# Buffers of the output matrix, order of the expert choice, and order of loads and splits at the first gather

### What is the reference?

```python
g = jax.nn.sigmoid(gates.reshape(B, S, N_BRANCH, D_MODEL))
merged = jnp.sum(g * up, axis=2)
m = merged @ w_out                                # 1024 x 1024
x = layer_norm(ALPHA * x + m, ln1_g, ln1_b)
...
logits = x2 @ w_router + b_router                 # 512 x 32
top_v, top_i = lax.top_k(logits, TOP_K)           # 4 of 32
gates = jax.nn.softmax(top_v, axis=-1)
...
h = xb @ w_gu[e] + b_gu[e]                        # for each expert's tokens
act = (upv + 1.0) * (gate * jax.nn.sigmoid(SWIGLU_ALPHA * gate))
y = act @ w_dn[e] + b_dn[e]
x = layer_norm(ALPHA * x + sum_of_gated_y, ln2_g, ln2_b)
```

### What was edited?

There are four parts.

1. Split buffers of W_OUT: chunks 26 to 29 take buffers 0, 2, 3, 1 instead of 0, 1, 2, 3. W_OUT+1 is split right behind W_OUT+0, once chunk 24 is used up; on ScalarE W_OUT+2 is split behind the last tile but one of merged_hi.
2. Three of VectorE's w_lo subtractions for expert 0 (chunks 0 to 2), which stood among the gate weights right behind row_ix, come after them and behind a new semaphore, gather_begun, that GpSimd raises once it has issued expert 0's gather.
3. The raw loads of chunks 8 to 11 of expert 0 wait until the gather of expert 0 has landed; the loads of expert 1 stand behind them in the same queue.
4. The one-hot choice and its sum (chosen, hits) are computed for the first three token tiles before the last tile's logits are waited for, then for the last tile, instead of for all four at the end. The difference for the softmax follows behind both.

```diff
--- before.py
+++ after.py
@@ -56,7 +56,21 @@
 
 def mix_slot(c):
 
-    return c % 2 if c < W_OUT + 2 else c - W_OUT
+    return c % 2 if c < W_OUT else (0, 2, 3, 1)[c - W_OUT]
+
+
+def mix_free(c):
+
+    return c - 1 if c <= W_OUT else (W_OUT - 1, W_OUT - 1, W_OUT)[c - W_OUT - 1]
+
+
+def mix_next(kind, n, c):
+
+    if kind == "up" and n == KT - 1:
+        return ()
+    if c is None:
+        return ()
+    return (W_OUT, W_OUT + 1) if c + 2 == W_OUT else (c + 2,)
 
 
 def by_tokens(mt):
@@ -292,7 +306,7 @@
                              "counted", "route_ready"))
         dve_step, act_step, bias_step = sem("dve_step"), sem("act_step"), sem("bias_step")
         extra_in, extra_step, extra_ready = sem("extra_in"), sem("extra_step"), sem("extra_ready")
-        end_step, slot_ready = sem("end_step"), sem("slot_ready")
+        end_step, slot_ready, gather_begun = sem("end_step"), sem("slot_ready"), sem("gather_begun")
 
         experts_done, end_var, end_std, end_ready = (sem(n) for n in ("experts_done", "end_var", "end_std", "end_ready"))
 
@@ -485,9 +499,9 @@
             bias_rows(first, gate_of=0)
             sp.wait_ge(x1_out, 16 * TT)
             sp.wait_ge(x1T_read, 2 * TT)
+            sp.wait_ge(logit_done, 2)
+            sp.wait_ge(first.gathered, 16)
             for c in (8, 9, 10, 11):
-                if c == 10:
-                    sp.wait_ge(logit_done, 2)
                 sp.dma_start(raw[c][:, :], wexp[c * P:(c + 1) * P, :]).then_inc(first.raw_in[c], 16)
             for j in range(CPE):
                 if j in (4, 5):
@@ -722,13 +736,14 @@
                 if t >= 2:
                     pe.wait_ge(sum_read, 2 * t + half - 3)
                 for n in (2 * half, 2 * half + 1):
+                    s = mix_slot(W_OUT + n)
                     if t == 0:
                         weights(W_OUT + n)
                     for k in range(4):
                         kk = n % 2 * 4 + k
                         pe.wait_ge(merged_lo_ready, kk + 1)
                         last = split3(b[:, :], merged_hi[:, kk, t * P:(t + 1) * P], merged_lo[:, kk, t * P:(t + 1) * P],
-                                      w_hi[n][:, k * 512:(k + 1) * 512], w_lo[n][:, k * 512:(k + 1) * 512],
+                                      w_hi[s][:, k * 512:(k + 1) * 512], w_lo[s][:, k * 512:(k + 1) * 512],
                                       kk == 0, kk == KT - 1)
                 if t == TT - 1 and half == 1:
                     last.then_inc(used, 4)
@@ -768,7 +783,7 @@
             x1_transposes(TT - 1)
             router(TT - 1)
 
-            pe.wait_ge(hits_ready, 1)
+            pe.wait_ge(hits_ready, 2)
             for t in range(TT):
                 for a in range(t + 1):
                     last = pe.matmul(bank[5][:, t * E:(t + 1) * E], before if a == t else ones_b, hits[:, a, :],
@@ -947,14 +962,13 @@
 
                 act_e.wait_ge(mix_in[c % RAW_MIX], 16 * (c // RAW_MIX + 1))
                 if c >= 2:
-                    act_e.wait_ge(used, min(c - 1, W_UP[-1]))
+                    act_e.wait_ge(used, mix_free(c))
                 n = D if c == 0 else CW
                 A(w_hi[mix_slot(c)][:, 0:n], raw[c % RAW_MIX][:, 0:n], ACT.Copy).then_inc(m_hi, 1)
 
             def after(kind, n):
-                c = freed(kind, n)
-                if c is not None and c + 2 < N_MIX:
-                    high(c + 2)
+                for c in mix_next(kind, n, freed(kind, n)):
+                    high(c)
 
             def copy_out(mt):
 
@@ -1081,8 +1095,9 @@
                 else:
                     act_e.wait_ge(merged_ready, n + 1)
                     A(merged_hi[:, n, :], mix_acc[n % 2][:, :], ACT.Copy).then_inc(merged_hi_ready, 1)
+                    if n == KT - 2:
+                        high(W_OUT + 2)
                 after(kind, n)
-            high(W_OUT + 2)
             high(W_OUT + 3)
 
             def place_high(e, j):
@@ -1221,9 +1236,8 @@
                     .then_inc(m_lo, 1)
 
             def after(kind, n):
-                c = freed(kind, n)
-                if c is not None and c + 2 < N_MIX and c + 2 not in POOL_MIX:
-                    low(c + 2)
+                for c in mix_next(kind, n, freed(kind, n)):
+                    low(c)
 
             def blocks(x, size):
                 return x[:, :].rearrange("p (n s) -> p n s", s=size)
@@ -1406,14 +1420,14 @@
                     link(dve.max(top_v[:, t, :], logits[:, t, :]))
                 for t in range(tiles.start, tiles.stop):
                     link(dve.max_index(top_i[:, t, :], top_v[:, t, :], logits[:, t, :]))
+                link(dve.tensor_copy(ix_f[:, tiles, :], top_i[:, tiles, 0:TOPK]))
+                link(TTO(chosen[:, tiles, :, :], iota[:, 0:E].unsqueeze(1).unsqueeze(1).to_broadcast([P, n, TOPK, E]),
+                         ix_f[:, tiles, :].unsqueeze(3).to_broadcast([P, n, TOPK, E]), ALU.is_equal))
+                with nc.allow_low_precision(reason="sums of zeros and at most one one"):
+                    dve.tensor_reduce(hits[:, tiles, :], chosen[:, tiles, :, :].rearrange("p t k e -> p t e k"), AX.X, ALU.add)\
+                       .then_inc(hits_ready, 1)
             TTO(exp4[:, :, :], top_v[:, :, 0:TOPK], top_v[:, :, 0:1].to_broadcast([P, TT, TOPK]), ALU.subtract)\
                 .then_inc(top_ready, 1)
-            link(dve.tensor_copy(ix_f[:, :, :], top_i[:, :, 0:TOPK]))
-            link(TTO(chosen[:, :, :, :], iota[:, 0:E].unsqueeze(1).unsqueeze(1).to_broadcast([P, TT, TOPK, E]),
-                     ix_f[:, :, :].unsqueeze(3).to_broadcast([P, TT, TOPK, E]), ALU.is_equal))
-            with nc.allow_low_precision(reason="sums of zeros and at most one one"):
-                dve.tensor_reduce(hits[:, :, :], chosen[:, :, :, :].rearrange("p t k e -> p t e k"), AX.X, ALU.add)\
-                   .then_inc(hits_ready, 1)
             rows = row_id.rearrange("p (k t) -> p t k", t=TT).unsqueeze(3).to_broadcast([P, TT, TOPK, E])
             TTO(row_of[:, :, :, :], chosen[:, :, :, :], rows, ALU.mult)
 
@@ -1444,19 +1458,20 @@
             link(STT(pair_ix[:, :], bank[6][:, 0:P], -1.0, unused[:, :], ALU.add, ALU.add))
             TS(row_ix[:, :], pair_ix[:, :], 2, None, ALU.logical_shift_right).then_inc(route_ready, 1)
 
-            place_low(0, 0)
             dve.wait_ge(gate_exp, 1)
             link(dve.tensor_reduce(exp_sum[:, :], exp4[:, :, :], AX.X, ALU.add))
             link(dve.reciprocal(exp_sum[:, :], exp_sum[:, :]))
             STT(gate_w[:, :, :], exp4[:, :, :], 1.0 / ALPHA, exp_sum[:, :].unsqueeze(2).to_broadcast([P, TT, TOPK]),
                 ALU.mult, ALU.mult).then_inc(gates_ready, 1)
-            place_low(0, 1)
-            place_low(0, 2)
             link(TS(over[:, :], counts[:, :], float(P), None, ALU.is_gt))
             for k in (2, 3):
                 link(STT(over[:, :], counts[:, :], float(k * P), over[:, :], ALU.is_gt, ALU.add))
             link(dve.tensor_reduce(junk[0:1, 0:1], over[:, :], AX.X, ALU.add))
             dve.tensor_copy(n_extra[:, :], junk[0:1, 0:1]).then_inc(route_ready, 1)
+            dve.wait_ge(gather_begun, 1)
+            for m in range(3):
+                place_low(0, m)
+
             def xe_low(w, h, src):
                 TTO(xe_lo[:, 4 * h:4 * h + 4, :], src[:, :].rearrange("p (k n) -> p k n", k=4),
                     xe_hi[:, 4 * h:4 * h + 4, :].bitcast(F32), ALU.subtract).then_inc(w.tr_lo, 1)
@@ -1652,6 +1667,7 @@
                 gather_gates(first, e + 1, e * NB)
 
             gather(first, 1, 0)
+            pool.tensor_tensor(pool_idle2[:, :], pool_idle2[:, :], pool_idle2[:, :], ALU.add).then_inc(gather_begun, 1)
             turns_of(pool, turn)
             pool.wait_ge(first.y_copied, E)
             add_rows(first, E, (E - 1) * NB)
```

### What did one profiled run look like?

One profiled execution on the slowest core, in us unless ns is written; L12 is line 12 of the kernel. 1 busy time (PEld: TensorE's weight loads), 2 busy tenths in 40 slices (PEclk: granted clock), 3 DMA queues, 4 the chain that ended last, 5 costly groups with the idle time before them and its releaser, 6 DMA issues.

```text
span 1648.0 us, 22303 instructions
## 1 busy us (share of the span) xinstructions
PE 1551.0 (94%) x7456; PEld 1245.4 (76%) x7456; DVE 1333.8 (81%) x1143; ACT 1027.8 (62%) x895; POOL 407.8 (25%) x312
## 2 busy tenths in 40 slices
PE   7899999998859999999999999999999999999991
PEld 5677666886747888888888888888888888888871
DVE  4653333545459999999999999999999999999994
ACT  4434335322227777777777777777777777777770
POOL 3000000000013432223432223432223432223420
PEclk9999999999869999999999999999999999999996
DMA  7122101237259999999999999999999999999943
GB/s 300 58 75 74 51 27 51 103 120 286 85 193 369 405 392 389 386 385 381 374 371 379 389 388 378 372 370 385 384 382 380 377 372 385 383 385 382 371 141 116
DMA packets 76544, 477.57 MB, mean 290 GB/s; under 512 B 12760, under 2 KB 14248, under 8 KB 23464
## 3 DMA queue, kind: packets, MB, share of 16 engines
q1 hardware_dynamic: 66136, 451.81, 69.9%
q0 software_dynamic: 10368, 25.20, 6.6%
HBM read 463.78 MB, written 24.19 MB: 296 GB/s over the span
## 4 chain that ended last, share of the span: by engine, by line
PE 87%; DVE 6%; ACT 3%; DMA 2%; issue 2%; SPq 0%; POOL 0%; POOLq 0%; ACTq 0%; DVEq 0%
PE bank L804 14%; PE bank L806 14%; PE bank L808 14%; PE bank L818 7%; PE bank L819 7%; PE bank L821 7%; PE bank L554 5%; PE bank L556 5%; PE bank L555 5%; PE bank L559 4%; ACT w_hi L952 1%; PE bank L696 1%; PE bank L672 1%; PE bank L793 1%; DVE scoreT L1278 1%
## 5 line engine op out<-in xcount | busy, mean ns | idle before, releaser
L1392 DVE TENSOR_TENSOR w_lo<-raw,w_hi 128x2048 fp32r<-128x2048 f32 x384 | 865.6, 2286 | 43.3 <-ACT w_hi L1090 43.3
L1090 ACT ACTIVATE w_hi<-raw 128x2048 fp32r<-128x2048 f32 x384 | 731.4, 1913 | 109.8 <-PE bank L808 103.6
L804 PE MATMUL bank<-w_hi,xe_hi 128*128 128x512 f32 x1024 | 412.4, 403 | 1.8 <-DVE w_lo L1392 1.8
L806 PE MATMUL bank<-w_lo,xe_hi 128*128 128x512 f32 x1024 | 400.3, 391 | 0.0
L808 PE MATMUL bank<-w_hi,xe_lo 128*128 128x512 f32 x1024 | 316.5, 390 | 0.0
L804 PEld LDWEIGHTS bank<-w_hi,xe_hi 128*128 128x128 f32 x1024 | 192.8, 188 | 52.4 <-issue 16.1
L1633 POOL COPY six_now<-row_ix 128x1 int32 (+1 forms) x32 | 64.1, 2004 | 674.2 <-ACT y_sb L1127 674.2
L808 PEld LDWEIGHTS bank<-w_hi,xe_lo 128*128 128x128 f32 x1024 | 192.5, 188 | 41.9
L806 PEld LDWEIGHTS bank<-w_lo,xe_hi 128*128 128x128 f32 x1024 | 193.0, 188 | 36.2
L818 PE MATMUL bank<-w_hi,aT_hi 128*128 128x512 f32 x512 | 199.3, 389 | 1.5 <-DVE aT_lo L1465 1.5
L819 PE MATMUL bank<-w_lo,aT_hi 128*128 128x512 f32 x512 | 199.2, 389 | 0.0
(11 more groups left out here) (222 smaller groups left out, 1809.7 us busy)
## 6 DMA issues: line engine op xcount, KB each, us to landing
raw<-in_wexp SPq DMA_DIRECT2D x384, 1024.0 KB, 7.7
raw<-in_wmix SPq DMA_DIRECT2D x29, 1024.0 KB, 4.8
bias_row<-bias_scratch SPq DMA_DIRECT2D x192, 3.0 KB
xT_in<-in_xT SPq DMA_DIRECT2D x4, 512.0 KB, 7.4
x<-in_x SPq DMA_DIRECT2D x1, 2048.0 KB, 7.7
x_scratch<-x SPq DMA_DIRECT2D x4, 512.0 KB, 3.4
end_x<-acc_scratch SPq DMA_DIRECT2D x4, 512.0 KB, 5.0
out<-ln_t SPq DMA_DIRECT2D x4, 512.0 KB, 2.6
```

Source lines behind the costliest of these rows:

```text
L804: pe.matmul(banks[b][:, :], xe_hi[:, k, :], w_hi[s][:, cols[b]], start=half == 1 and k == 0, stop=False)
L806: pe.matmul(banks[b][:, :], xe_hi[:, k, :], w_lo[s][:, cols[b]], start=False, stop=False)
L1090: A(w_hi[j % 4][:, :], raw[j][:, :], ACT.Copy).then_inc(first.hi, 1)
L1392: TTO(w_lo[j % 4][:, :], raw[j][:, :], w_hi[j % 4][:, :].bitcast(F32), ALU.subtract)\
```

### How fast was the old version?

| | |
|---|---|
| median of 3 runs | 1652.4 us (1650.09 to 1653.41) |
| profiled execution, its own time | 1649.76 us |
| span in the trace | 1648.0 us |
| mean granted clock of TensorE, share of full speed | 0.974 |
| TensorE (PE) busy | 1551.0 us, 94% of the span |
| VectorE (DVE) busy | 1333.8 us, 81% |
| ScalarE (ACT) busy | 1027.8 us, 62% |
| GpSimd (POOL) busy | 407.8 us, 25% |
| chain that ended last | PE 87%, DVE 6%, ACT 3%, DMA 2%, issue 2% |

### What was expected?

The expert loop keeps TensorE full from 478 us on, so only time taken out before it counts, in the serial stretch from 374 to 478 us. Sum: 4.0 + 1.2 + 3.5 = 8.7 us, so 1643.7 us; range 1640 to 1648.5 us.

### Did it help?

About level: a run takes 0.47% less time than it did.

The changed kernel takes 1645.16 us (median of 6 runs, 1641.75 to 1645.73), the kernel before 1652.58 us in the same session (6 runs, 1650.09 to 1653.53). The ratio is 0.9953, 95% interval 0.9940 to 0.9966: 0.47% faster, 7.8 us by the ratio, of which the noise leaves 5.6 to 9.9 us.

The account below looks back on a forecast made before the run.

Parts of the forecast that it names:

- W_OUT's buffers: Before the later projection tiles: W_OUT+1 gets an early-free buffer, replacing TensorE's 6.38 us idle; tiles start some 4 us earlier.
- 1.3 us for the last merged tile and 1.6 us for W_OUT+2: TensorE's remaining waits around the first output projection, once W_OUT+1 is split early: about 1.3 and 1.6 us.
- The choices of three tiles: Router: three tiles' choices move into VectorE's 4.02 us wait for the last router tile, taking 1.2 us off the chain.
- about a quarter: Behind VectorE's router wait: the 1.05 us reduction and the comparison before it shrink to about a quarter.
- The first gather: Expert 0's rows land by 470 us; VectorE's three w_lo are last, xe_lo starts at 473.1 instead of 476.64: 3.5 us.
- The other side: Later raw loads delay the first few experts, more than 10 us in all, about 1656 us; chance of slower 0.03.

### Why was the prediction right?

The main cause of the 0.47%: TensorE stood idle in three serial places ahead of the expert loop (for the second chunk of W_OUT, for the choice of experts, for the gathered rows of expert 0), and the change took 3.70, 1.18 and 3.63 us out of them, while the loop itself kept its length, 1117.75 us from expert 0's chunk 6 to the last activation in both traces. Less 0.87 us given back to TensorE's clock, that is 7.64 us, and the ratio of the times says 7.8 us of 1652.6. The prediction had 8.7 us, with the same three places; most of the difference is the clock term, which its sum did not have.

1. **W_OUT's buffers, 4 us forecast, 3.70 measured.** The mechanism was as told: the split of W_OUT+1 no longer waits for buffer 1, and TensorE's 6.38 us of idle time there is gone. Run alone, this part gave a ratio of 0.9975 (0.9964 to 0.9985), 4.1 us, and the same 62.47 us from the last gate tile to the last residual as the whole change, against 66.17. The two waits left were not those forecast, though. The prediction had 1.3 us for the last merged tile and 1.6 us for W_OUT+2. TensorE in fact waited 2.18 us earlier on, for VectorE to empty a bank of the branch products, then ran several of the next products at about 0.43 us each instead of 0.23 (granted clock 0.58 from 382.8 to 386.8 us; before, 0.50 from 391.2 to 395.2 us, behind the 6.38 us: the slow stretch was moved and hardly shortened, eleven products in 4.21 us where it had been 4.57), and waited 0.86 us at W_OUT+2. The prediction followed the 2.2 us by which VectorE was pushed back into the merged tiles and forgot the banks that VectorE frees on the way there. The two waits come to 3.04 us, against 2.9 forecast, so it was luck that the size came out nearly right with the waits in other places. The 4 us was also more than the prediction's own numbers gave: 6.38 - 2.9 is 3.5 us. Measured, the idle time fell by 6.38 - 3.04 = 3.34 us, and the slow products gave the other 0.36.

2. **The choices of three tiles, 1.2 us forecast, 1.18 measured** (last residual to row_ix 23.72, then 22.54 us; 23.73 with the buffers alone). The work went into a wait of 4.02 us, of which 2.29 us are still left, so it costs nothing there. Behind the wait, the reduction fell from 1.05 to 0.37 us and the comparison from 0.69 to 0.29 us, less than the "about a quarter" forecast; about 0.1 us more came from the softmax difference, which now follows behind them.

3. **The first gather, 3.5 us forecast, 3.63 measured** (from row_ix, the list of rows, to xe_lo, the low part of the gathered and transposed rows: 13.08, then 9.45 us). Here the prediction said that two things slow the gather, VectorE beside GpSimd and raw loads beside the transfer, and that with both gone VectorE's own three w_lo would be last. Each was shown. With the w_lo alone put back behind row_ix, the index copy took 2.07 us and the gather instruction 2.75 us, as before, but the transfer took 5.86 us instead of 7.83 since no raw load ran beside it: 1.97 us are the loads'. With the w_lo moved, copy and instruction took 0.19 and 1.10 us, and the rows landed in 4.3 us (4.0 and 4.14 us in the two other kernels with the w_lo moved): the instruction's 2.75 - 1.10 = 1.65 us account for the rest, as 5.86 - 1.65 = 4.21 us. And with xe_lo moved ahead of the third w_lo, it started another 1.95 us earlier and the ratio was 0.9934 (0.9918 to 0.9950), so VectorE's order was last in the changed kernel. The second gather, expert 1's, shows the raw loads' part by itself: its instruction takes 1.06 us in both kernels, but it lands after 4.1 us before and 8.8 us in the changed kernel, where the late raw loads run beside it. Nothing waits for it, as the loop's length says. The Trainium skill, GPSIMD Engine Reference, section 1 (Specifications), says that GpSimd shares its SBUF interfaces with VectorE, with contention where a VectorE instruction has two SBUF inputs. w_lo is such a subtraction (raw and w_hi), and the trace agrees: the same copy of 128 x 1 takes 2.07 us when it starts 0.26 us behind a w_lo of 2.28 us, and 0.19 us without one. VectorE's timeline of the kernel before has the w_lo:

```profile
463.71 2.28 DVE L1392 TENSOR_TENSOR w_lo<-raw,w_hi 128x2048 fp32r<-128x2048 f32 x1
```

GpSimd's timeline of the changed kernel has a second such case, the index copy of the next gather:

```profile
468.13 1.67 POOL L1631 COPY gix_now<-row_ix 128x1 int32<-128x1 int32 x1 [5.11 <-PE bank L573]
```

Each copy ends within 0.05 us of the w_lo beside it: at 466.04 us, the w_lo at 465.99 us; at 469.80 us, the third w_lo of the changed kernel at 469.76 us. Both copies end as if they had waited the subtraction out. The gather's instruction (from 466.92 to 469.67 us) ended about 1 us behind the first of the two w_lo beside it, an estimate from their 4.49 us from 466.41 us on. That is close to its own 1.10 us, so it may have waited in the same way, but no run here separates this.

4. **What the prediction credited to the wrong part.** It did not tell apart how the raw loads leave the gather's way. The loads of chunks 8 to 11 never ran beside it: in the kernel before they were issued from 448.7 us, had landed by about 460.4 us, and the gather went out at 466.9. The ones beside it were expert 1's, released by each w_lo from 466.0 us on. SyncE's timeline of the kernel before:

```profile
448.69 2.36 SPq L491 DMA_DIRECT2D raw<-in_wexp  x4
466.02 5.23 SPq L499 DMA_DIRECT2D raw<-in_wexp  x3
```

Moving the w_lo behind the gather's issue moves those too, so the added wait for the gather changes nothing: without it the ratio was 0.9954 (0.9938 to 0.9969), against 0.9953, and xe_lo came at 9.45 us again. That wait matters only where the w_lo stay in place.

5. **The other side**, that later raw loads leave the loop behind, did not happen: chunks 8 to 11 are issued 17 us later (466.07 instead of 448.69 us; 21 us later against row_ix, where the prediction had about 20), and the loop takes 1117.75 us either way.

6. **Not in the sum: TensorE's clock at the loop's start, 0.87 us.** From xe_lo to the end of chunk 2, where ScalarE begins w_hi of chunk 6, the changed kernel needs 12.10 us instead of 11.23. The timeline of TensorE in the changed kernel:

```profile
466.13 1.94 PE L573 MATMUL bank<-cst,x_rows 128*128 128x128 f32 x8 [6.72 <-DMA x_rows<-x_scratch,gix_now]
470.42 0.60 PE L808 MATMUL bank<-bias_row,cst_b 3*128 3x512 bf16 x2 [2.35 <-DVE xe_lo L1476]
...
475.38 0.75 PE L823 MATMUL bank<-w_hi,xe_lo 128*128 128x512 f32 x2
475.97 0.40 PE L819 MATMUL bank<-w_hi,xe_hi 128*128 128x512 f32 x1
```

and in the kernel before:

```profile
477.38 0.61 PE L793 MATMUL bank<-bias_row,cst_b 3*128 3x512 bf16 x2 [0.56 <-DVE xe_lo L1461]
...
479.79 1.05 PE L808 MATMUL bank<-w_hi,xe_lo 128*128 128x512 f32 x2
480.65 0.45 PE L804 MATMUL bank<-w_hi,xe_hi 128*128 128x512 f32 x1
```

The windows view of the changed kernel has the granted clock behind POOL's column (0.50, then 1.00, the levels of 1.2 and 2.4 GHz):

```profile
470.40:475.40 5.00, 4.98 (x13) 3.58 (x14) 2.76 (x2) 0.00 (x0) 1.06 (x1) 0.50 1.00 420
476.00:479.00 3.00, 3.00 (x15) 2.45 (x14) 0.00 (x0) 0.00 (x0) 0.00 (x0) 1.00 1.03 427
```

The products run at the lower level until about 475.6 us, 5 us behind the start of the bias products, where the kernel before got the higher one after 3.3 us. TensorE had stood idle 2.35 us between the transposes and the bias products instead of 0.56 us, but this stretch came out at 11.45 to 12.65 us over the four experiments without following the idle time (12.65 us with the idle time of before), so the cause of its length isn't settled by these runs.

What the profiles leave open is the tail: 42.38 us from the last activation to the end before, 44.37 us after, and 42.16 to 44.04 us over the experiments. In the changed kernel's trace the granted clock from 1602 to 1607 us is 0.66, where the kernel before has 1.00 from 1608 to 1613 us, at the same distance from the last activation. It is one execution of each, and the ratios of times fit the stretch ahead of the loop without the tail: 7.8 us by the ratio against 7.64 us, 4.1 against 3.61 with the buffers alone, 7.6 against 7.71 without the wait for the gather, 5.3 against 5.43 with the w_lo back, 10.9 against 10.20 with xe_lo ahead. So nothing says that the change costs there.

### What carries over to other kernels?

A buffer assignment by parity can tie the first piece of a new phase to the last user of the old one; put that piece where room is free early, and count the splits that move ahead against everything the same engine has to release, banks as well as tiles. Behind the last index of a gather, keep VectorE's long subtractions of two SBUF tensors away until the gather instruction is out (the small operations around it, under 0.4 us each, left the index copy at 0.19 us), then put its work by what TensorE needs first: here the operand of the first product (xe_lo), not the third weight chunk, for another 1.95 us in the trace. Before adding a wait that keeps transfers apart, look in the timeline of the queue whether those transfers are issued at that time at all.

### What was not expected of the hardware?

A copy of one int32 per partition on GpSimd took 2.07 us beside a VectorE subtraction that reads two SBUF tensors, and 0.19 us without one; the indirect DMA's instruction took 2.75 us against 1.10 us. The same gather of 128 rows landed after 7.83 us, 5.86 us and 4.0 to 4.3 us: with w_lo and raw loads beside it, with w_lo alone, with neither. A second gather, whose instruction was not slowed, landed after 4.1 us without raw loads beside it and after 8.8 us with them. Between one execution and the next, the part ahead of the change moved by up to 1.6 us (373.67 to 375.31 us) and the part behind the loop by up to 2.2 us (42.16 to 44.37 us), while the loop agreed to 0.02 us in six traces.
